# First mixer: the layer norm's subtraction moved from GpSimd to VectorE, and one convolution tap from VectorE to ScalarE

### What is the reference?

```python
def conv_mixers(h, w_in, conv_a_w, conv_a_b, ln_a_g, ln_a_b, conv_b_w, w_out):
    z = h @ w_in                                   # 1024 -> 2560 columns
    a_val, a_gate, b_gate, c_gate, b_val = jnp.split(z, [512, 1024, 1536, 2048], axis=-1)
    a = a_val * jax.nn.sigmoid(a_gate)
    a = causal_depthwise_conv(a, conv_a_w) + conv_a_b          # 31 taps
    a = jax.nn.silu(layer_norm(a, ln_a_g, ln_a_b))             # over 512 channels
    bo = b_gate * causal_depthwise_conv(c_gate * b_val, conv_b_w)   # 3 taps
    return jnp.concatenate([a, bo], axis=-1) @ w_out

def reference(x, ...):
    h = x                                          # (16, 2048, 1024)
    h = h + conv_mixers(rms_norm(h, ...), ...)     # first mixer
    h = h + squared_relu_mlp(rms_norm(h, ...), ...)
    h = h + chunked_spatial_gating(rms_norm(h, ...), ...)
    h = h + squared_relu_mlp(rms_norm(h, ...), ...)
    return rms_norm(h, final_norm_g)
```

### Which lines change?

The subtraction of the mean (four per tile, 128x1024 f32 each) is issued on VectorE instead of GpSimd, where it stands behind the root and ahead of the multiply of the same block. The scaling that begins the 3-tap convolution (four per tile, 128x1024 f32) is a ScalarE activation instead of a VectorE `tensor_scalar`.

```diff
                 for m in range(4):
                     blkv = a_conv.v[:, 4 * m:4 * m + 4, :]
                     bk = a_conv.ki(4 * m, 4 * m + 4)
-                    for eng, t_, op in (("pool", ln_mean, ALU.subtract), ("dve", ln_rstd, ALU.mult)):
+                    for eng, t_, op in (("dve", ln_mean, ALU.subtract), ("dve", ln_rstd, ALU.mult)):
                         lazy(m, eng, lambda e, blkv=blkv, t_=t_, op=op: e.tensor_tensor(
                             out=blkv, in0=blkv, in1=t_.v.unsqueeze(1).to_broadcast([128, 4, TP]), op=op),
                             bk + t_.k(), bk)
...
                 cur_, prv = (lambda a, b_: cg.v[:, a:b_, 1:1 + TP]), (lambda a, b_: cg.v[:, a:b_, 0:TP])
-                small("dve", lambda e: e.tensor_scalar(out=cv, in0=cur_(0, 4), scalar1=wc(2), scalar2=None, op0=ALU.mult),
+                small("act", lambda e: e.activation(out=cv, in_=cur_(0, 4), func=AF.Copy, scale=wc(2)),
                       cg.k() + [("sm",)], cc_.k())
```

### Where does the old version spend its time?

The page is one execution under the profiler, slowest core; times in us unless marked ns, Lnnn a source line. Parts: engine busy times, 40 slices in busy tenths (PEclk is TensorE's granted clock), DMA queues, the critical chain, the costliest instruction groups (busy, mean ns, idle before and its releaser), DMA issues.

```text
span 2638.0 us, 40660 instructions; the slowest of 8 cores (2625.3 to 2638.0 us)
## 1 busy us (share of the span) xinstructions
PE 2552.2 (97%) x12952; PEld 1218.5 (46%) x12952; DVE 1397.5 (53%) x2269; ACT 1052.1 (40%) x1792; POOL 834.5 (32%) x1028
## 2 busy tenths in 40 slices
PE   5879999999999999999999999999999999999998
PEld 2434444444454444444454444454445444445443
DVE  4754546654566335664457533564345653357334
ACT  2433245434344226534533423643443433364323
POOL 2225342534313223333411323233431133314323
PEclk9989999999999999999999999999999999999999
DMA  9858894676752223167555223214446333302322
GB/s 193 214 138 200 193 198 120 140 143 139 243 182 100 106 89 120 41 181 190 170 202 176 89 95 130 73 53 164 148 144 216 108 118 115 127 30 106 117 90 80
DMA packets 121904, 361.33 MB, mean 137 GB/s; under 512 B 24416, under 2 KB 70496, under 8 KB 104672
## 3 DMA queue, kind: packets, MB, share of 16 engines
q1 hardware_dynamic: 73536, 230.67, 25.3%
q0 software_dynamic: 37072, 55.58, 14.0%
q10 hardware_dynamic: 11088, 72.49, 7.7%
HBM read 326.20 MB, written 88.08 MB: 157 GB/s over the span
## 4 chain that ended last, share of the span: by engine, by line
PE 87%; DMA 7%; DVE 4%; issue 2%; SPq 1%; ACT 1%; ACTq 0%; DVEq 0%; POOL 0%; POOLq 0%
PE bank L926 34%; PE bank L838 25%; PE bank L779 11%; PE bank L766 8%; DMA scr_s<-Z 4%; PE bank L909 3%; PE bank L605 2%; PE bank L1049 2%; DVE Z L438 2%; DMA Z<-ev_w_in 1%; PE bank L715 1%; DMA scr_a<-Z 1%; PE bank L1288 1%; SPq L1119 1%; DMA Z<-scr_s 0%
## 5 line engine op out<-in xcount | busy, mean ns | idle before, releaser
L926 PE MATMUL bank<-Z 128*128 128x512 bf16 x4096 | 910.3, 379 | 0.0
L438 POOL TENSOR_TENSOR Z<-Z 128x512 bf16<-128x512 f32 x512 | 530.7, 1050 | 737.5 <-ACT Z L823 437.1
L787 DVE TENSOR_TENSOR h<-bank,h 128x512 f32<-128x512 f32 x640 | 431.0, 688 | 489.8 <-PE bank L926 386.2
L926 PEld LDWEIGHTS bank<-Z 128*128 128x128 bf16 x4096 | 399.5, 98 | 475.4
L438 DVE TENSOR_TENSOR Z<-bank,Z 128x512 f32<-128x512 f32 x336 | 232.0, 691 | 481.9 <-PE bank L838 463.9
L838 PE MATMUL bank<-Z 128*128 128x512 f16 x1792 | 429.9, 380 | 9.6 <-DVE Z L438 9.4
L766 PE MATMUL bank<-xnT,Z 128*128 128x512 f16 x1792 | 398.9, 382 | 5.6 <-DVE Z L1152 2.2
L845 ACT ACTIVATE Z<-bank 128x512 f32<-128x512 f32 x336 | 189.6, 589 | 527.9 <-PE bank L838 525.4
L823 ACT ACTIVATE Z<-Z 128x512 f32<-128x512 f32 x336 | 211.3, 630 | 333.0 <-DVE Z L438 332.8
L838 PE MATMUL bank<-xnT,Z 128*128 128x512 f16 x1344 | 327.5, 380 | 0.0
L838 PEld LDWEIGHTS bank<-Z 128*128 128x128 f16 x1792 | 174.6, 98 | 223.8 <-issue 15.1
(11 more groups left out here) (100 smaller groups left out, 1768.9 us busy)
## 6 DMA issues: line engine op xcount, KB each, us to landing
Z<-wcache SPq DMA_DIRECT2D x66, 1024.0 KB, 4.9
Z<-wcache SPq DMA_DIRECT2D x55, 896.0 KB, 4.9
wcache<-Z ACTq DMA_DIRECT2D x29, 1024.0 KB, 8.3
wcache<-Z SPq DMA_DIRECT2D x28, 896.0 KB, 8.5
Z<-w POOLq DMA_DIRECT2D x48, 512.0 KB, 6.4
Z<-wcache ACTq DMA_DIRECT2D x21, 1024.0 KB, 6.0
h<-x SPq DMA_DIRECT2D x32, 512.0 KB, 10.2
Z<-w POOLq DMA_DIRECT2D x16, 1024.0 KB, 12.8
```

What stands on the lines that cost most here:

```text
L438: P.op(eng, lambda e: e.tensor_tensor(out=out, in0=in0, in1=in1, op=op), reads=reads, writes=writes)
L787: small("dve", lambda e: e.tensor_tensor(out=h[:, tb, d * 512:(d + 1) * 512], in0=banks[b][:], in1=h[:, tb, d * 512:(d + 1) * 512], op=ALU ...
L926: r = e.matmul(banks[b][:], lhsT=lhs(kc, tb), rhs=where[slot].v[:, kc, :], start=start and x_ == 0, stop=stop and x_ == len(ks) - 1)
```

### What were the times without the change?

| | before |
|---|---|
| time, median of 3 | 2641.08 us (2637.53 to 3118.6) |
| the profiled execution, and its span | 2640.4 us, 2638.0 us |
| TensorE (PE) busy | 2552.2 us, 97% |
| VectorE (DVE) busy | 1397.5 us, 53% |
| ScalarE (ACT) busy | 1052.1 us, 40% |
| GpSimd (POOL) busy | 834.5 us, 32% |
| chain that ended last: stores to `scr_s` | 4% |
| PE's waits for `scr_s` at the projection, tile 1, 2, 3, 4 | 14.0, 3.8, 6.0, 4.0 us |
| from 767 to 810 us (tile 2): PE, DVE, ACT, POOL busy of 43 us | 38.99, 32.88, 13.34, 1.55 us |
| ACT on 128x1024 f32 to bf16, Square (L558), mean | 1056 ns |
| stores to `scr_s`, issue to landing, on the chain | 2.30 to 14.49 us |

### Faster or slower?

About level: a run takes 0.41% less time than it did.

The changed kernel takes 2628.72 us (median of 6), the kernel before 2639.95 us beside it (median of 6): 11.2 us less. The ratio is 0.9959, with a 95% interval of 0.9939 to 0.9979, so it is faster by 0.2 to 0.6%. The profiled execution took 2627.72 us with a span of 2625.2 us.

A forecast was written before the change was run, and what follows sets the result against it. TensorE, busy 97% of the span, was taken to carry the kernel. A head start of 2.7 to 3.2 us per tile, 10 to 12 us in four, gave 2631 us, range 2622 to 2641 us.

The forecast's parts named there:

- VectorE waits for GpSimd's subtraction: Ahead of the root: two VectorE operations take 2.54 and 2.38 us beside GpSimd; emptying GpSimd returns about 4.1 us.
- The head start, less what is added: Root to second store: 4.4 us won, 1.2 us subtraction added per multiply; first Silu 3.2, second store 2.7 us earlier.
- What comes through per tile: At the output projection: 2.7 to 3.2 us won in each tile, 10 to 12 us in four, about 0.4%.
- the 27.9 us of waits: TensorE's waits at the output projection for transposed blocks of the normalised branch, four tiles together; the most to win back.
- the way to a slower kernel: Stores travel beside weight loads: if the moved issue meets these worse, about 3 us per tile are lost, kernel 2652 us.
- The tap: Four scalings of 0.743 us leave VectorE for ScalarE, 3.0 us per tile; 0.7 us counted towards the second store.

### Why was the prediction right?

The forecast was 2631 us, faster by about 10 us (0.4%); measured were 2628.7 us, faster by 11.2 us, with a ratio of 0.9959 (0.9939 to 0.9979). The times of the experiments in this part are medians of the even executions. The main cause is the one that was forecast: with the subtractions off GpSimd, two 256-element VectorE operations ahead of the root take 0.42 and 0.43 us instead of 2.54 and 2.38 us. That is 4.1 us at the head of a chain (root, multiply, Silu, four stores and their reads) that TensorE waits for at the output projection. With the subtraction moved alone, the kernel took 2628.9 us against 2640.8 us, the whole gain, and TensorE's waits for the stores in tiles 2 to 4 fell from 4.1, 4.4 and 3.7 us to 0.1, 0.1 and 0.7 us; on another chip it took 2630.6 us against 2638.8, and the full change 2628.7 us. With the full change and 4.2 us of VectorE work put back ahead of the root, the kernel took 2647.8 us. That takes the gain away again, but mostly on another path: of the 4.2 to 4.5 us that TensorE then waited per tile at the projection only 0.7 to 1.3 us ended with the stores, the rest with branch B's delayed work on VectorE and ScalarE.

**VectorE waits for GpSimd's subtraction.** This step held. In the kernel before, GpSimd's subtractions take 2.4 us each and VectorE's two operations beside them as long, although alone they take 0.4 us. When the subtractions stayed on GpSimd but began only behind the reciprocal, the two operations were as fast as in the changed kernel, and the multiply (3.21 us instead of 1.22), the scaling (2.93 instead of 0.75) and a copy of 4 elements (2.30 instead of 0.16) were held in their place; that kernel took 2653.0 us against 2640.8, because TensorE stood 3.7 us per tile or more in branch B until VectorE had emptied a bank, while its waits for the stores were shorter than before. The Trainium skill, SBUF — State Buffer, section "SBUF: two separate sides", calls the port pair that VectorE and GpSimd share an exclusive lock, held for the whole instruction, which a VectorE operation needs that has two SBUF inputs or runs in a two-port performance mode. The trace agrees: operations of 256 elements that take 2.54 and 2.38 us beside GpSimd instructions of 2.4 us, and a 4-element copy that takes 2.30 us, are blocked and not slowed in proportion.

**The head start, less what is added.** The forecast put the first store 3.2 us and the second 2.7 us earlier; by the means over eight cores they went out 3.0 us (14.9 to 11.9) and 2.6 us earlier (20.0 to 17.4) in tiles 2 and 4.

**What comes through per tile.** The forecast was 2.7 to 3.2 us in each of four tiles. This was the mis-sized term, in two opposite ways. In tiles 2 to 4 the rest of the projection began 4.1 to 4.5 us earlier, because a shorter wait also spares TensorE's clock: behind waits of 3.8 and 4.0 us the granted clock was 0.71 for 5.8 us and 0.58 for 7.0 us, a loss of 1.7 and 2.9 us; behind waits of 1.6 and 0.6 us it was 1.00. The prediction counted the wait alone, and called the 27.9 us of waits the most that could be won, which leaves that part out. In tile 1, where weights are still loaded and written back beside the stores, nothing came through: the second store went out 4.7 us earlier on average (25.5 to 20.8), but took 19.9 us to land instead of 11.6, and the third went out 2.9 us later (38.9 to 41.8). This is the way to a slower kernel that the prediction had named, earlier stores that meet the weight transfers at a worse moment, in one tile instead of four. Which of the transfers beside it holds the store was not isolated. Three tiles give 13.1 us, tile 1 takes 0.5 us, and 12.6 us compare with a measured 11.2 us. That the total came out so near the forecast is partly luck: more than forecast came through in three tiles and nothing in the fourth.

**The clock's part.** It can be read from the same means: TensorE's waits in tiles 2 to 4 fell from 13.2 to 3.7 us, by 9.5 us, and the stage by 13.1 us, 3.6 us more. The granted clock itself gives the same: counted over TensorE's busy time in this stage (from the statistics to the rest of the projection) and averaged over eight cores, what it lost against the full clock fell from 1.3, 1.3 and 1.4 us in tiles 2 to 4 to 0.4, 0.0 and 0.0 us.

**The tap.** Counted with 0.7 us per tile on the way to the second store, it does move that store by 0.9 us (20.0 to 19.1 with the tap moved alone). In time it shows little: alone 2639.3 us against 2640.8 (ratio 0.9966, interval 0.9923 to 1.0008), and on top of the subtraction 2628.7 against 2630.6 us, with intervals that cover each other. With the subtraction alone TensorE's waits at the projection were already down to 1.4, 1.4 and 1.9 us in tiles 2 to 4, of which the stores ended 0.1, 0.1 and 0.7 us, and little was left for the tap to save there.

### What carries over to other kernels?

An idle engine is no free place for work: 2.4 us instructions of GpSimd put a 0.4 us VectorE operation back by 2 us each, and where those operations headed a chain that TensorE waits for, taking the work onto VectorE itself was the faster way, although VectorE was the busier engine. Look for short operations whose duration equals that of another engine's instruction beside them. And when a TensorE wait of about 4 us is shortened, count the matmuls behind it at full clock as well, and look at each stage separately, since the same head start can be lost where the transfers are crowded. An experiment that puts a delay back has to be read by its waits too: here both such runs lost their time mostly where TensorE waits for VectorE, and not in the chain that they were built to test.

### What did the runs show of the hardware beyond what was expected?

- VectorE operations with one SBUF input were held as well: a scaling of 1024 elements took 2.93 us beside GpSimd's subtraction and 0.75 us alone, and a copy of 4 elements 2.30 us and 0.16 us. The expectation had excluded them. The reciprocal (1.75 us with and without GpSimd beside it) was not held, and neither was the multiply with a bank as one input (0.63 us both times).
- The Trainium skill, SBUF — State Buffer, section "SBUF: two separate sides", gives the two-port performance mode as the second case of the lock. The trace doesn't contradict it, but no row names the mode of an instruction: the scaling runs at 0.73 ns per element (0.75 us for 1024) and is held, the reciprocal at 6.8 ns (1.75 us for 256) and is not.
- ScalarE's scaled copy of 1024 f32 elements to f32 took 1.14 us, where 1.06 us had been taken from its Square to bf16.
